# Two spectrum tables instead of three, SiLU's input loaded first in whole pieces, and constants and bias rows on GpSimd

## The chip, the cores and the metric

The kernel runs on one core of a Trainium2 chip. The metric is the device time of one execution in microseconds. The profiled execution is described by its span, from its first instruction to its last.

## The reference, cut to what matters

Two layers of a diffusion backbone are computed for 128 context and 256 latent tokens of width 1024. Each layer is a SwiGLU, a mixing stage and a second SwiGLU, each behind an RMSNorm that is scaled and shifted by a modulation: SiLU(c) times w_mod, nine vectors of 1024 for each layer. The mixing stage has Fourier, Hyena and attention heads side by side. The Hyena heads convolve with long filters, which depend on weights alone; with n = 128 (context) and n = 256 (latent):

```python
hyena_mix(u):                       # u: 768 of the projection's columns, per layer
    v, g1, g2 = split(short_conv(u))
    k = hyena_filters(n, w1, b1, w2, b2, w3, freq, decay)
    z = g1 * fft_long_conv(v, k[:, 0], bias[0])
    return g2 * fft_long_conv(z, k[:, 1], bias[1])

hyena_filters(n, ...):
    h = sin(freq * (feats @ w1 + b1))
    h = sin(freq * (h @ w2 + b2))
    h = (h @ w3).reshape(n, 2, 2, 256) * exp(-t * abs(decay))
    return concat([h[:, 0], 0, reversed(h[1:, 1])])     # 2n long, two directions

fft_long_conv(u, k, bias):
    return irfft(rfft(u, 2n) * rfft(k, 2n))[:n] / (2n) + u * bias
```

## The kernel before

**The work and its order.** Weights are streamed. Each large product runs as three TensorE passes over split operands (w_hi with h_hi, w_hi with h_lo, w_lo with h_hi; lines 589 to 591); ACT makes the high parts (L1058) and VectorE the low parts (L1374). The program is written out for each engine, and each engine runs its own in order; semaphores tie them together. SP issues the large weight loads: the modulation blocks w_m (512 KB each, four slots, L449) and the weight units w_raw (L446). A slot of w_m is loaded again when the matmuls that read it have run (the semaphore mod_used).

**The prologue**, ahead of the first main matmul, has three interleaved threads:

- *Modulation.* ACT applies SiLU to the conditioning (tile csil, L1017). Its load L1005 writes two columns of each 32-column row of csil, eight bytes a piece, 1024 pieces. TensorE multiplies csil with the blocks of w_m: function job_rows, 32 matmuls for four blocks (L598). VectorE copies the rows out (job_copy, L1267), TensorE transposes them (job_turn, L617), and VectorE adds the bias (job_finish, L1316). This is done for two modulation vectors, the scale and the shift of the first norm.
- *Filters.* Two matmuls with a sine behind each (matmuls L664 and L670, range reduction on VectorE L1326 to L1337, Sin on ACT L1022) give f_h. VectorE forms the sum and the difference of the two directions' weights (f_ws, f_wd; L1342, L1343) and the absolute decay (f_dec, L1340), ACT the windows (f_win, six Exp, L1026). TensorE then makes 12 filter outputs of 512 columns (function filters, L638), in five PSUM banks, and VectorE multiplies each by its window into f_s and f_d (filter_tiles, L1354 and L1357). Row 0 of each sequence takes the bias: VectorE's four steps L1362 and four L1365, on one partition; each pair raises the semaphore f_hs.
- *Spectra.* TensorE multiplies f_s and f_d with Fourier matrices (f_cst; function spectrum, L655 for the context, L659 for the latent tokens), ACT copies the results into f_spec (spectrum_copies, L1036), and GpSimd stores them to device memory (spec; L554 to L556). There are three tables of latent and three of context spectra: the real part, the imaginary part, and a second real part for the product with the imaginary part of the data, because frequency 0 and the highest frequency share a row.

TensorE's order around the change is:

```python
            job_turn(1, f_rows[:, 0, :])
            pe.wait_ge(mod_copied.sem, 1)
            job_rows(32, range(MSLOT))
            spectrum(0, range(8))
            job_rows(32, range(MSLOT, KT))
            spectrum(1, range(4))
            pe.wait_ge(mod_ready.sem, 1)
            job_turn(2, f_rows[:, 1, :])
            spectrum(1, range(4, 8))
            pe.wait_ge(f_copied.sem, f_copied.at(DEPTH - 1, 8))
```

ACT issues nine loads at its start, in this order: f_head, f_feat, the conditioning, two of f_w3, f_dec, f_bias, f_neg, f_cst. VectorE waits for five of them at once (f_par_loaded, L1339) between the first and the second range reduction.

**Later**, in each layer, GpSimd loads the constants (cst) and the spectra (spc) back in four pieces each (L573), behind units of the input projection; VectorE waits for all of them ahead of L1593 and uses the spectra in function product (L1622 to L1633).

Of the kernel before, what the change touches and what calls it, by code (L numbers as in the profile page):

```python
# [15 lines left out]
P = 128  # L16
# [18 lines left out]
ORD = 2  # L35
# [78 lines left out]
def _dft(n):  # L114


    t = np.arange(n)[:, None].astype(np.float64)
    f = np.arange(n)[None, :].astype(np.float64)
    w = np.pi / n * t * f
    re, im = np.cos(w), -np.sin(w)  # L120
    im[:, 0] = np.cos(np.pi * t[:, 0])
    fwd = np.concatenate([re, im], axis=1)
    g_re, g_im = 2 * np.cos(w.T), -2 * np.sin(w.T)
    g_re[0] = 1.0
    g_im[0] = np.cos(np.pi * t[:, 0])
    inv = np.concatenate([g_re, g_im], axis=0) / (2 * n) / (2 * n)
    return fwd, inv
# [8 lines left out]
def _filter_dft():  # L136

    def parts(n):
        f = _dft(n)[0]
        re, im = f[:, :n], 2 * f[:, n:]  # L140
        im[:, 0] = 0.0
        ny = re[:, 0:P].copy()
        ny[:, 0] = f[:, n]
        return [re[:, i:i + P] for i in range(0, n, P)] + [im[:, i:i + P] for i in range(0, n, P)] + [ny]
    return np.concatenate([_tiles(np.concatenate(parts(NLAT), axis=1)), np.concatenate(parts(NCTX), axis=1)], axis=1)


def _constants():
# [32 lines left out]
    for i, n in enumerate((NCTX, NLAT)):  # L181
# [46 lines left out]
def build(nc, x_in, c_in, w_mod, vecs, b_mod, w_gu, w_dn, w_in, w_out, consts, feats, tneg, fhead, fpar,  # L228
# [4 lines left out]
    with ctx:  # L233
# [70 lines left out]
        spc = mx("spc", [P, SPEC])  # L304
        z_at = mo[0]
# [32 lines left out]
        f_spec = [at("f_spec0", [P, 8, 512], F32, f_sp0_at), at("f_spec1", [P, 8, 512], F32, f_sp1_at)]  # L338
# [21 lines left out]
        def spectra(t):  # L360

            lat = [t[:, i * 1024:(i + 1) * 1024].rearrange("p (t o c) -> p t o c", t=2, o=ORD) for i in range(3)]
            cx = [t[:, 3072 + i * 512:3584 + i * 512].rearrange("p (t o c) -> p t o c", t=1, o=ORD) for i in range(3)]
            return lat, cx
# [17 lines left out]
        csil_ready, const_ready = S("csil_ready", 0), S("const_ready", 0)  # L382
        coef_ready = S("coef_ready", 6, 1)
# [31 lines left out]
        f_hs, f_copied, f_stored = S("f_hs", 2), S("f_copied", 8), S("f_stored", 48)  # L415
# [123 lines left out]
        def _(pool):  # L539
# [6 lines left out]
            for v in range(2):  # L546
                nc.gpsimd.memset(pick[:, v, v:v + 1], 1.0).then_inc(const_ready.sem, 1)
            nc.gpsimd.affine_select(out=ident[:, :], in_=ident[:, :], compare_op=ALU.not_equal, fill=1.0, base=0,
                                    pattern=[[-1, P]], channel_multiplier=1).then_inc(const_ready.sem, 1)
            for layer in range(0, DEPTH):  # L550
                pool.wait_ge(f_copied.sem, f_copied.at(layer, 8))
# [1283 lines left out]
```

## Time and profile before

| | us |
|---|---|
| median of three runs (lowest, highest) | 1595.73 (1593.76, 1597.06) |
| profiled execution, its own time | 1595.85 |
| span of the profiled execution | 1594.0 |
| busy in the span: PE, PEld | 1534.2, 1441.0 |
| busy in the span: DVE, ACT, POOL | 952.0, 661.3, 16.9 |

PE is TensorE's matmuls, PEld its weight loads, DVE VectorE, POOL GpSimd. SPq, ACTq and POOLq are the same engines where they issue transfers. A float32 matmul runs as two passes, and the trace counts passes. What an idle engine waited for stands in brackets behind a row.

### The profile page before, as it was taken

The numbers are of one execution on the slowest core, as the hardware profiler recorded it, in microseconds if no ns is written. First come the engines' busy times: TensorE is split into PE (matmuls) and PEld (weight loads), VectorE is DVE, ScalarE is ACT, GpSimd is POOL, SyncE is SP. The second block draws the span as 40 slices with busy tenths as digits, with TensorE's granted clock in tenths as the row PEclk, the third lists the DMA queues.
The fourth block names the chain that finished last, engine by engine and source line by source line (L and its number), as shares of the span: only waits on it lengthen the run. The fifth ranks groups of instructions, "written<-read, shape, count | busy, mean of one in ns | idle before, by whom it ended". The sixth has DMA issues, their size and how long they took to land.

```text
span 1594.0 us, 22787 instructions
## 1 busy us (share of the span) xinstructions
PE 1534.2 (96%) x9142; PEld 1441.0 (90%) x9142; DVE 952.0 (60%) x1709; ACT 661.3 (41%) x1114; POOL 16.9 (1%) x40
## 2 busy tenths in 40 slices
PE   5999999999989999999999999999998999999997
PEld 2599999998968899999999999999896789999997
DVE  5378785326585687774347878532658566555433
ACT  2543344324536544344344334432444654444431
POOL 0000000000000000000000000000000000000000
PEclk8999999999999999999999999999999999999998
DMA  7855455555602455434355555555461153333431
GB/s 268 316 211 192 160 191 194 199 182 212 198 2 94 170 207 191 170 123 145 127 177 198 174 178 183 184 186 219 172 213 33 58 178 131 122 121 131 142 124 66
DMA packets 70201, 260.64 MB, mean 164 GB/s; under 512 B 9261, under 2 KB 11598, under 8 KB 69712
## 3 DMA queue, kind: packets, MB, share of 16 engines
q1 hardware_dynamic: 64880, 241.61, 43.9%
q0 software_dynamic: 3264, 15.47, 2.5%
q10 hardware_dynamic: 1952, 2.10, 0.5%
q8 instruction: 73, 1.20, 0.3%
q14 instruction: 32, 0.26, 0.1%
HBM read 251.28 MB, written 6.55 MB: 162 GB/s over the span
## 4 chain that ended last, share of the span: by engine, by line
PE 84%; DVE 10%; ACT 3%; DMA 2%; issue 1%; SPq 0%; ACTq 0%; DVEq 0%
PE bank L589 25%; PE bank L591 25%; PE bank L590 25%; PE bank L598 2%; DVE x L1485 1%; DVE y L1483 1%; DVE h_lo L1424 1%; DVE sb_s L1673 1%; PE bank L659 1%; PE bank L841 1%; PE bank L962 1%; DMA w_raw<-w_gu 1%; DVE w_lo L1374 1%; PE bank L698 1%; PE bank L912 1%
## 5 line engine op out<-in xcount | busy, mean ns | idle before, releaser
L1374 DVE TENSOR_TENSOR w_lo<-w_raw,w_hi 128x1024 fp32r<-128x1024 f32 (+2 forms) x288 | 373.3, 1297 | 427.8 <-ACT w_hi L1058 426.6
L589 PE MATMUL bank<-h_hi,w_hi 128*128 128x386 f32 (+1 forms) x1760 | 602.3, 342 | 10.2 <-DVE h_lo L1424 7.4
L591 PE MATMUL bank<-h_hi,w_lo 128*128 128x386 f32 (+1 forms) x1760 | 596.6, 339 | 0.0
L590 PE MATMUL bank<-h_lo,w_hi 128*128 128x386 f32 (+1 forms) x1760 | 595.9, 339 | 0.0
L1058 ACT ACTIVATE w_hi<-w_raw 128x1024 fp32r<-128x1024 f32 (+2 forms) x288 | 321.8, 1118 | 422.4 <-DMA w_raw<-w_dn 193.9
L589 PEld LDWEIGHTS bank<-h_hi,w_hi 128*128 128x128 f32 x1760 | 332.0, 189 | 24.4 <-DVE h_lo L1424 13.9
L590 PEld LDWEIGHTS bank<-h_lo,w_hi 128*128 128x128 f32 x1760 | 332.7, 189 | 0.0
L591 PEld LDWEIGHTS bank<-h_hi,w_lo 128*128 128x128 f32 x1760 | 332.2, 189 | 0.0
L589 PE MATMUL bank<-hid_hi,w_hi 128*128 128x384 f32 x704 | 237.8, 338 | 0.0
L591 PE MATMUL bank<-hid_hi,w_lo 128*128 128x384 f32 x704 | 236.6, 336 | 0.0
L590 PE MATMUL bank<-hid_lo,w_hi 128*128 128x384 f32 x704 | 236.6, 336 | 0.0
L1112 ACT ACTIVATE sg<-sg,gate_b 128x128 f32<-128x128 f32 (+1 forms) x176 | 71.1, 451 | 162.4 <-DVE sg L1508 162.4
L589 PEld LDWEIGHTS bank<-hid_hi,w_hi 128*128 128x128 f32 x704 | 132.3, 188 | 3.3 <-issue 3.3
L590 PEld LDWEIGHTS bank<-hid_lo,w_hi 128*128 128x128 f32 x704 | 132.4, 188 | 0.0
L591 PEld LDWEIGHTS bank<-hid_hi,w_lo 128*128 128x128 f32 x704 | 132.4, 188 | 0.0
L1281 DVE SCALAR_TENSOR_TENSOR acc<-w_m,csil,acc 128x1024 f32<-128x1024 f32 x84 | 103.7, 1275 | 0.0
L1119 ACT ACTIVATE hid_hi<-hm 128x384 fp32r<-128x384 f32 x88 | 46.4, 527 | 97.8 <-DVE hm L1521 97.8
L1521 DVE SCALAR_TENSOR_TENSOR hm<-hm,up_b,sg 128x128 f32<-128x128 f32 (+1 forms) x176 | 65.8, 415 | 4.9 <-ACT sg L1112 2.1
L598 PE MATMUL bank<-w_m,csil 128*32 128x256 f32 x768 | 55.9, 437 | 11.1 <-ACT csil L1017 7.6
L598 PEld LDWEIGHTS bank<-w_m,csil 128*32 128x32 f32 x768 | 24.5, 122 | 37.1 <-issue 10.7
L1514 DVE COPY up_b<-bank 128x2 f32<-128x2 f32 x88 | 13.5, 154 | 64.1 <-PE bank L591 63.8
L1527 DVE TENSOR_TENSOR hid_lo<-hm,hid_hi 128x384 fp32r<-128x384 f32 x88 | 48.5, 552 | 2.4 <-ACT hid_hi L1119 2.4
(188 smaller groups left out, 1000.3 us busy)
## 6 DMA issues: line engine op xcount, KB each, us to landing
w_raw<-w_gu SPq DMA_DIRECT2D x176, 512.0 KB, 3.5
w_m<-w_mod SPq DMA_DIRECT2D x144, 512.0 KB, 5.4
w_raw<-w_dn SPq DMA_DIRECT2D x64, 704.0 KB, 4.1
w_raw<-w_in SPq DMA_DIRECT2D x26, 512.0 KB, 3.9
w_raw<-w_out SPq DMA_DIRECT2D x16, 512.0 KB, 3.8
cst<-consts POOLq DMA_DIRECT2D x8, 672.0 KB, 8.5
spc<-spec POOLq DMA_DIRECT2D x8, 576.0 KB, 5.3
spec<-f_spec POOLq DMA_DIRECT2D x2, 1280.0 KB, 9.2
```

Source lines behind the costliest of these rows:

```text
L589: mm(out, w_hi[:, wn, c], rhs_hi, start=first, stop=False)
L590: mm(out, w_hi[:, wn, c], rhs_lo, start=False, stop=False)
L591: return mm(out, w_lo[s][:, c], rhs_hi, start=False, stop=last)
L598: last = mm(bank[to][32 * j:32 * j + 32, 0:256], csil[:, kt, :], w_m[:, kt % MSLOT, 256 * j:256 * j + 256], start=kt == 0, stop=kt == KT - 1)
L659: last = mm(bank[o % 5][:, :], f_cst[:, kt * 640 + j * P:kt * 640 + (j + 1) * P], src[:, 1 + kt, :], start=kt == 0, stop=kt == 1)
L1058: A(w_hi[:, unit % HIS, 0:n], w_raw[unit % RAW][:, 0:n], ACT.Copy).then_inc(unit_hi.sem, 1)
L1112: last = A(sg[:, half, c], sg[:, half, c], ACT.Silu, bias=gate_b[:, half, s:s + 1])
L1119: A(hid_hi[:, j, :], hm[:, half, :], ACT.Copy).then_inc(hid_hi_done.sem, 1)
L1281: last = STT(out=acc[:, v, :], in0=w_m[:, kt % MSLOT, :], scalar=csil[:, kt, v:v + 1], in1=acc[:, v, :], op0=ALU.mult, op1=ALU.add)
L1374: TT(w_lo[unit % RAW][:, 0:n], w_raw[unit % RAW][:, 0:n], w_hi[:, unit % HIS, 0:n], ALU.subtract).then_inc(unit_lo.sem, 1)
L1521: last = STT(out=hm[:, half, c], in0=hm[:, half, c], scalar=up_b[:, half, s:s + 1], in1=sg[:, half, c], op0=ALU.add, op1=ALU.mult)
L1527: TT(hid_lo[:, j, :], hm[:, half, :], hid_hi[:, j, :], ALU.subtract).then_inc(hid_lo_done.sem, 1)
```

## The change

The Fourier matrices of the Hyena convolution are taken at frequencies shifted by a half, so that no row is shared by two frequencies. Each spectrum then has two tables, and product uses the real part where it used the second real part. Per layer there are six spectrum outputs (NSP) instead of eight, of 512 columns each; f_cst shrinks from 1664 to 1280 columns, and the spectra are stored by one transfer a layer.

ACT issues the conditioning's load first, into a contiguous place (c_raw, a part of mod that is written later), and SiLU writes from there into csil ahead of the loads of f_w3. GpSimd issues the loads of f_neg, f_dec, f_bias and f_cst behind its fills. It also forms f_ws and f_wd, and does the bias rows in smaller steps. VectorE takes the absolute decay behind the second range reduction.

The diff, without the Fourier matrices' own lines, the tile and semaphore declarations and lines where only a count changes:

```diff
 MIX_COLS = dict(f_lat=1024, f_ctx=256, cs64=256, rope=512, g_lat=1024, g_ctx=256, fn_lat=1024, fn_ctx=256,
-                mask=768, filt=1664)
+                mask=768, filt=1280)
 ROT = HD // 4
 CST = sum(MIX_COLS.values()) - MIX_COLS["filt"]
-SPEC = 3 * 2 * 512 + 3 * 512
+SPEC = 2 * 2 * 512 + 2 * 512
+NSP = SPEC // 512
 
...
 
-            lat = [t[:, i * 1024:(i + 1) * 1024].rearrange("p (t o c) -> p t o c", t=2, o=ORD) for i in range(3)]
-            cx = [t[:, 3072 + i * 512:3584 + i * 512].rearrange("p (t o c) -> p t o c", t=1, o=ORD) for i in range(3)]
+            lat = [t[:, i * 1024:(i + 1) * 1024].rearrange("p (t o c) -> p t o c", t=2, o=ORD) for i in range(2)]
+            cx = [t[:, 2048 + i * 512:2560 + i * 512].rearrange("p (t o c) -> p t o c", t=1, o=ORD) for i in range(2)]
             return lat, cx
...
                                     pattern=[[-1, P]], channel_multiplier=1).then_inc(const_ready.sem, 1)
+            pool.dma_start(f_neg[:, 0:3], tneg).then_inc(f_par_loaded.sem, 16)
+            pool.dma_start(f_dec[:, :, :],
+                           fpar[:, :, FP_DEC:FP_DEC + 512].rearrange("l p v -> p l v")).then_inc(f_par_loaded.sem, 16)
+            pool.dma_start(f_bias[:, :, :],
+                           fpar[:, 0:1, FP_BIAS:FP_BIAS + 512].rearrange("l p v -> p l v")).then_inc(f_par_loaded.sem, 16)
+            pool.dma_start(f_cst[:, :], consts[:, CST:]).then_inc(f_cst_loaded.sem, 16)
+            pool.wait_ge(f_w_loaded.sem, 32)
+            pool.sem_inc(pool_stage.sem, 1)
+            nc.gpsimd.tensor_tensor(f_ws[:, :], f_w3[:, 0, :], f_w3[:, 1, :], ALU.add).then_inc(f_weights.sem, 1)
+            nc.gpsimd.tensor_tensor(f_wd[:, :], f_w3[:, 0, :], f_w3[:, 1, :], ALU.subtract).then_inc(f_weights.sem, 1)
+            for tt in range(2):
+                if tt:
+                    pool.wait_ge(f_hs.sem, 2)
+                else:
+                    pool.wait_ge(f_par_loaded.sem, 48)
+                nc.gpsimd.tensor_scalar(f_bias[0:1, :, :], f_bias[0:1, :, :], (2.0 * NCTX, NLAT / NCTX)[tt], None,
+                                        ALU.mult).then_inc(f_bias_scaled.sem, 1)
+                pool.wait_ge(f_bias_scaled.sem, tt + 1)
+                pool.wait_ge(f_taken.sem, 4 * tt + 4)
+                for l in range(DEPTH):
+                    nc.gpsimd.tensor_tensor(f_d[l][0:1, tt, :], f_d[l][0:1, tt, :], f_bias[0:1, l, :], ALU.add)
+                    nc.gpsimd.tensor_scalar(f_s[l][0:1, tt, :], f_s[l][0:1, tt, :], 0.5, None,
+                                            ALU.mult).then_inc(f_halved.sem, 1)
+                    pool.wait_ge(f_halved.sem, 2 * tt + l + 1)
+                    nc.gpsimd.tensor_tensor(f_s[l][0:1, tt, :], f_s[l][0:1, tt, :], f_d[l][0:1, tt, :],
+                                            ALU.add).then_inc(f_hs.sem, 1)
             for layer in range(0, DEPTH):
-                pool.wait_ge(f_copied.sem, f_copied.at(layer, 8))
+                pool.wait_ge(f_copied.sem, f_copied.at(layer, NSP))
                 pool.sem_inc(pool_stage.sem, 1)
                 sp_ = f_spec[layer][:, :, :].rearrange("p a b -> p (a b)")
-                pool.dma_start(spec[layer, :, 0:2560], sp_[:, 0:2560]).then_inc(f_stored.sem, 16)
-                pool.dma_start(spec[layer, :, 2560:3072], sp_[:, 512:1024]).then_inc(f_stored.sem, 16)
-                pool.dma_start(spec[layer, :, 3072:4608], sp_[:, 2560:4096]).then_inc(f_stored.sem, 16)
-            pool.wait_ge(f_stored.sem, f_stored.at(DEPTH - 1, 48))
+                pool.dma_start(spec[layer, :, :], sp_).then_inc(f_stored.sem, 16)
+            pool.wait_ge(f_stored.sem, f_stored.at(DEPTH - 1, 16))
             pool.sem_inc(pool_stage.sem, 1)
...
                 for i in parts:
-                    o = 12 + 8 * l + i
-                    j = (5, 6, 7, 0, 1, 2, 3, 4)[i]
+                    o = 12 + NSP * l + i
+                    j = (4, 5, 0, 1, 2, 3)[i]
                     bank_free(o)
                     if i == 0:
                         pe.wait_ge(f_cst_loaded.sem, 16)
                         pe.wait_ge(f_hs.sem, l + 1)
-                    if i == 3:
+                    if i == 2:
                         pe.wait_ge(f_hs.sem, 2 + l + 1)
                         pe.wait_ge(f_taken.sem, 12)
-                    src = f_d[l] if j in (2, 3, 6) else f_s[l]
-                    if j >= 5:
-                        last = mm(bank[o % 5][:, :], f_cst[:, 1280 + (j - 5) * P:1280 + (j - 4) * P], src[:, 0, :],
+                    src = f_d[l] if j in (2, 3, 5) else f_s[l]
+                    if j >= 4:
+                        last = mm(bank[o % 5][:, :], f_cst[:, 1024 + (j - 4) * P:1024 + (j - 3) * P], src[:, 0, :],
                                   start=True, stop=True)
                     else:
                         for kt in range(2):
-                            last = mm(bank[o % 5][:, :], f_cst[:, kt * 640 + j * P:kt * 640 + (j + 1) * P],
+                            last = mm(bank[o % 5][:, :], f_cst[:, kt * 512 + j * P:kt * 512 + (j + 1) * P],
                                       src[:, 1 + kt, :], start=kt == 0, stop=kt == 1)
...
             job_rows(32, range(MSLOT))
-            spectrum(0, range(8))
+            spectrum(0, range(NSP))
             job_rows(32, range(MSLOT, KT))
-            spectrum(1, range(4))
+            spectrum(1, range(3))
             pe.wait_ge(mod_ready.sem, 1)
             job_turn(2, f_rows[:, 1, :])
-            spectrum(1, range(4, 8))
-            pe.wait_ge(f_copied.sem, f_copied.at(DEPTH - 1, 8))
+            spectrum(1, range(3, NSP))
+            pe.wait_ge(f_copied.sem, f_copied.at(DEPTH - 1, NSP))
             pe.wait_ge(shift_lo.sem, 1)
...
             act.sem_inc(hid_hi_done.sem, 2)
+            act.dma_start(c_raw, c_in).then_inc(c_loaded.sem, 16)
             act.dma_start(f_head[:, :], fhead).then_inc(f_head_loaded.sem, 16)
             act.dma_start(f_feat[:, :], feats).then_inc(f_head_loaded.sem, 16)
-            act.dma_start(csil[:, :, 0:2], c_in).then_inc(c_loaded.sem, 16)
+            act.wait_ge(c_loaded.sem, 16)
+            A(csil[:, :, 0:2], c_raw, ACT.Silu).then_inc(csil_ready.sem, 1)
             for l in range(DEPTH):
                 r = slice(FW * l, FW * l + FW)
                 act.dma_start(f_w3[r, :, :].rearrange("p a b -> p (a b)"),
-                              fpar[l, r, FP_W3:FP_W3 + 1024]).then_inc(f_par_loaded.sem, 16)
-            act.dma_start(f_dec[:, :, :],
-                          fpar[:, :, FP_DEC:FP_DEC + 512].rearrange("l p v -> p l v")).then_inc(f_par_loaded.sem, 16)
-            act.dma_start(f_bias[:, :, :],
-                          fpar[:, 0:1, FP_BIAS:FP_BIAS + 512].rearrange("l p v -> p l v")).then_inc(f_par_loaded.sem, 16)
-            act.dma_start(f_neg[:, 0:3], tneg).then_inc(f_par_loaded.sem, 16)
-            act.dma_start(f_cst[:, :], consts[:, CST:]).then_inc(f_cst_loaded.sem, 16)
-            act.wait_ge(c_loaded.sem, 16)
-            A(csil[:, :, 0:2], csil[:, :, 0:2], ACT.Silu).then_inc(csil_ready.sem, 1)
-
+                              fpar[l, r, FP_W3:FP_W3 + 1024]).then_inc(f_w_loaded.sem, 16)
 
...
             first_hi(range(4))
-            spectrum_copies(0, range(5))
+            spectrum_copies(0, range(4))
             first_hi(range(4, KT))
-            spectrum_copies(0, range(5, 8))
+            spectrum_copies(0, range(4, NSP))
             act.wait_ge(xsq_added.sem, 1)
             first_square(3)
             hi_part(0, 0)
-            spectrum_copies(1, range(3))
+            spectrum_copies(1, range(2))
             hi_part(0, 1)
-            spectrum_copies(1, range(3, 5))
+            spectrum_copies(1, range(2, 4))
             hi_part(0, 2)
             act.wait_ge(coef_ready.sem, 1)
             A(h_hi[:, :, T:TB], coef_b[:, :, :], ACT.Copy).then_inc(shift_hi.sem, 1)
-            spectrum_copies(1, range(5, 8))
+            spectrum_copies(1, range(4, NSP))
             hi_part(0, 3)
...
                 TS(f_a[:, :], f_a[:, :], 3.1415925, -3.1415925, ALU.min, ALU.max).then_inc(f_arg.sem, 1)
-                if n == 0:
-                    dve.wait_ge(f_par_loaded.sem, 80)
+                if n:
+                    dve.wait_ge(f_par_loaded.sem, 48)
                     STT(out=f_dec[:, :, :], in0=f_dec[:, :, :], scalar=-1.0, in1=f_dec[:, :, :], op0=ALU.mult,
                         op1=ALU.max).then_inc(f_dec_ready.sem, 1)
-                    TT(f_ws[:, :], f_w3[:, 0, :], f_w3[:, 1, :], ALU.add).then_inc(f_weights.sem, 1)
-                    TT(f_wd[:, :], f_w3[:, 0, :], f_w3[:, 1, :], ALU.subtract).then_inc(f_weights.sem, 1)
             job_copy(0, f_rows[:, 0, :])
...
                                ALU.mult).then_inc(f_taken.sem, 1)
-                for l in range(DEPTH if tt < 2 else 0):
-
-                    dve.wait_ge(f_taken.sem, 4 * tt + 4)
-                    STT(out=f_d[l][0:1, tt, :], in0=f_bias[0:1, l, :], scalar=2.0 * (NCTX, NLAT)[tt],
-                        in1=f_d[l][0:1, tt, :], op0=ALU.mult, op1=ALU.add).then_inc(dve_step.sem, 1)
-                    dve.wait_ge(dve_step.sem, ch.at(ch.step()))
-                    STT(out=f_s[l][0:1, tt, :], in0=f_s[l][0:1, tt, :], scalar=0.5, in1=f_d[l][0:1, tt, :],
-                        op0=ALU.mult, op1=ALU.add).then_inc(f_hs.sem, 1)
 
...
                     dve.wait_ge(dve_step.sem, ch.at(ch.step()))
-                    TT(t1, ui, C_, ALU.mult).then_inc(dve_step.sem, 1)
+                    TT(t1, ui, A_, ALU.mult).then_inc(dve_step.sem, 1)
                     dve.wait_ge(dve_step.sem, ch.at(ch.step()))
```

## Rows read from the trace of the kernel before

**Rows 1.** Stages: length, busy PE, PEld, DVE, ACT, POOL, granted clock, DMA share, GB/s
```profile
0.00:68.00 68.00, 51.25 (x245) 20.50 (x246) 36.77 (x68) 30.07 (x53) 4.55 (x18) 0.90 0.77 278
68.00:390.00 322.00, 318.30 (x1978) 307.93 (x1982) 190.85 (x313) 120.58 (x182) 3.29 (x7) 1.00 0.55 193
```

**Rows 2.** Chain that ended last, first 130 us: start, duration, what
```profile
5.52 10.65 DMA f_neg<-tneg
...
33.15 3.78 PE bank L638 x6
36.92 0.62 PE bank L617 x2
...
40.52 2.77 PE bank L655 x6
...
58.45 6.88 PE bank L659 x16
...
66.00 1.93 PE bank L598 x32
```

**Rows 3.** Timeline, first 80 us: start, duration, engine, line, operation
```profile
0.88 0.20 POOL L541 MEMSET ones<- 128x128 f32 x1
...
1.05 0.30 POOL L543 MEMSET csil<- 128x240 f32 x1
...
1.30 0.64 ACTq L1004 DMA_DIRECT2D f_feat<-feats  x1
...
1.69 0.28 POOL L548 TENSOR_SCALAR_AFFINE_SELECT ident<-ident 128x128 f32<-128x128 f32 x1
1.97 0.66 ACTq L1005 DMA_DIRECT2D csil<-c_in  x1
...
3.33 1.64 PE L664 MATMUL bank<-f_feat,f_head 33*128 33x384 f32 x2 [3.33 <-DMA f_feat<-feats]
...
12.26 0.22 ACT L1017 ACTIVATE csil<-csil 128x16 f32<-128x16 f32 x1 [4.50 <-DMA csil<-c_in]
...
18.54 0.67 DVE L1326 TENSOR_SCALAR f_a<-bank,f_head 128x384 f32<-128x384 f32 x1
...
22.20 0.52 ACT L1022 ACTIVATE f_h<-f_a 128x384 f32<-128x384 f32 x1 [9.32 <-DVE f_a L1337]
...
23.01 0.64 PE L598 MATMUL bank<-w_m,csil 128*32 128x256 f32 x8 [0.16 <-DMA w_m<-w_mod]
...
24.04 3.79 ACT L1026 ACTIVATE f_win<-f_dec,f_neg 128x512 f32<-128x512 f32 x6
...
29.78 0.68 DVE L1362 SCALAR_TENSOR_TENSOR f_d<-f_bias,f_d 1x512 f32<-1x512 f32 x1
...
37.56 1.27 DVE L1357 TENSOR_TENSOR f_s<-bank,f_win 128x512 f32<-128x512 f32 x2
...
55.88 0.42 DVE L1267 COPY f_rows<-bank 128x256 f32<-128x256 f32 x1
...
57.64 0.14 PEld L617 LDWEIGHTS bank<-ident,f_rows 128*128 128x128 f32 x1 [0.24 <-issue]
```

**Rows 4.** Stages again; queue of w_m until 9 us: packets, MB, share
```profile
4.00:8.00 4.00, 0.97 (x2) 0.00 (x0) 2.82 (x6) 1.28 (x1) 0.00 (x0) 1.00 0.94 305
...
20.00:24.00 4.00, 3.55 (x30) 0.86 (x28) 2.32 (x5) 1.78 (x2) 0.00 (x0) 0.66 1.07 448
...
q1 hardware_dynamic: 518, 1.93, 60.9%
```

**Rows 5.** Landing of spec, then of spc; timeline of POOL and DVE there
```profile
DMA to landing us min/median/max: 7.9/10.9/12.5
...
DMA to landing us min/median/max: 4.4/5.3/6.0
...
408.58 0.54 POOL L573 DMA_DIRECT2D spc<-spec  x1 [3.71 <-PE bank L591]
...
434.88 1.48 DVE L1593 TENSOR_TENSOR rt<-rt,cst 128x1280 f32<-128x1280 f32 x1
```

More of the change, by code:

```diff
@@ L117, in _dft @@
     t = np.arange(n)[:, None].astype(np.float64)
-    f = np.arange(n)[None, :].astype(np.float64)
+    f = np.arange(n)[None, :].astype(np.float64) + 0.5
     w = np.pi / n * t * f
[L120 to L126, printed above, removed]
+    fwd = np.concatenate([np.cos(w), -np.sin(w)], axis=1)
+    inv = np.concatenate([2 * np.cos(w.T), -2 * np.sin(w.T)], axis=0) / (2 * n) / (2 * n)
     return fwd, inv
@@ L139, in parts @@
         f = _dft(n)[0]
[L140 to L145, printed above, removed]
+        return np.concatenate([f[:, :n], 2 * f[:, n:]], axis=1)
+    return np.concatenate([_tiles(parts(NLAT)), parts(NCTX)], axis=1)
 def _constants():
@@ L304, in build @@
         spc = mx("spc", [P, SPEC])
+        mo[0] += 64
         z_at = mo[0]
@@ L337, in build @@
         f_d = [f_d0, fx("f_d1", [P, 3, 512])]
-        f_spec = [at("f_spec0", [P, 8, 512], F32, f_sp0_at), at("f_spec1", [P, 8, 512], F32, f_sp1_at)]
+        f_spec = [at("f_spec0", [P, NSP, 512], F32, f_sp0_at), at("f_spec1", [P, NSP, 512], F32, f_sp1_at)]
         f_cst, f_neg = fx("f_cst", [P, MIX_COLS["filt"]]), fx("f_neg", [P, 4])
@@ L382, in build @@
         csil_ready, const_ready = S("csil_ready", 0), S("const_ready", 0)
+        c_raw = mod[:, DEPTH - 1, 0:2 * KT].rearrange("p (k s) -> p k s", s=2)
         coef_ready = S("coef_ready", 6, 1)
@@ L414, in build @@
         f_weights, f_win_done, f_out, f_taken = S("f_weights", 0), S("f_win_done", 1), S("f_out", 0), S("f_taken", 6)
-        f_hs, f_copied, f_stored = S("f_hs", 2), S("f_copied", 8), S("f_stored", 48)
+        f_w_loaded = S("f_w_loaded", 0)
+        f_bias_scaled, f_halved = S("f_bias_scaled", 0), S("f_halved", 0)
+        f_hs, f_copied, f_stored = S("f_hs", 2), S("f_copied", NSP), S("f_stored", 16)
         coef_a0, shift_hi, shift_lo = S("coef_a0", 0), S("shift_hi", 0), S("shift_lo", 0)
@@ L1031, in spectrum_copies @@
                 for i in parts:
-                    o, j = 12 + 8 * l + i, (5, 6, 7, 0, 1, 2, 3, 4)[i]
+                    o, j = 12 + NSP * l + i, (4, 5, 0, 1, 2, 3)[i]
                     act.wait_ge(f_out.sem, o + 1)
@@ L1117, in tile_steps @@
                     if layer == n == j == 0:
-                        act.wait_ge(f_stored.sem, f_stored.at(DEPTH - 1, 48))
+                        act.wait_ge(f_stored.sem, f_stored.at(DEPTH - 1, 16))
                     A(hid_hi[:, j, :], hm[:, half, :], ACT.Copy).then_inc(hid_hi_done.sem, 1)
@@ L1608, in product @@
                 def product(o_, st):
-                    A_, B_, C_ = [t[:, :, o_, :] for t in spectra(spc)[st]]
+                    A_, B_ = [t[:, :, o_, :] for t in spectra(spc)[st]]
                     nt_ = 2 - st
```

## The prediction

> **What bounds the kernel now.** I read the table of stages first. From 68 to 390 us TensorE is busy for 318.30 of 322.00 us at a granted clock of 1.00; in the first 68 us it is busy for 51.25 only, at 0.90 [rows 1]. All that the change touches lies in those 68 us, but for the spectrum tables that each layer loads back. So the question is how far the first main matmul (L589, behind the modulation matmuls that end at 67.93) moves, and whether anything later gives it back.
>
> Then the chain that ended last, inside this stretch [rows 2]. Call the first spectrum matmul (L655, at 40.52) T0. Ahead of T0 the chain waits for the small load f_neg (10.65 us, until 16.17), runs through the second sine and the Exp windows, and then through a ping-pong of filter matmuls and VectorE products until 36.92; a transpose of 0.62 and 32 modulation matmuls of 2.98 bring it to T0. After T0 it is TensorE nearly alone: five groups of 52 spectrum passes, the first six in 2.77 us, the last 16 in 6.88, so 0.43 us each, with modulation matmuls between them and 1.93 us more of these at the end.
>
> The timeline shows why the front is late [rows 3]: SiLU's input lets SiLU start only at 12.26, and the first modulation matmuls wait for SiLU, although w_m's queue had moved 1.93 MB by 9 us [rows 4]. w_m's four slots are reloaded as they are used, so the second four blocks land late too: the last of their matmuls start at 23.01 and end at 23.65.
>
> **The change, part by part.** Times are the profiled execution's own: span 1594.0, device time 1595.85, so 1.85 lies outside the span; the median of the runs, 1595.73, is 0.12 below it.
>
> *SiLU's input first, in whole pieces.* Nearest rows: f_feat, issued at 1.30, let its matmul start at 3.33 (2.0 us); the old load, in 1024 pieces of 8 bytes, took 10.3 from its issue at 1.97. The new one, 128 pieces of 64 bytes issued near 0.9, resembles f_feat, so I take 2.0. ACT issues three loads until about 2.6, loads its table (1.3, as between sine and windows) and runs SiLU (0.22): ready at 4.1 instead of 12.48. f_head and f_feat go 0.6 us later, and so does the first sine, which is still done when the first four modulation blocks are.
>
> *Modulation.* Those blocks can now be used as they land, until about 10, and the second filter matmul follows at 11. Each used slot is reloaded at once, so the last of the eight is set by bytes: 4.19 MB of w_m, 0.15 of vec and bmod, 0.18 of f_head and f_feat, 0.52 each of f_w3 and f_dec, 0.655 of f_cst: 6.2 MB from about 2.3 us on. At 305 GB/s, as between 4 and 8 us, that is until 22.6; at 448, as between 20 and 24, until 16.1 [rows 4]. I take 390, nearer the upper, since the 1024 small pieces that shared the queues are gone: 18.2, and with the last matmuls 19.0. The filters start there, 4.6 us sooner than at 23.65.
>
> *VectorE before the filters.* f_dec's wait stands behind the second argument now, and f_ws and f_wd leave for GpSimd. Argument two takes 3.66 us (18.54 to 22.20): 11.9 to 15.5. Sine 0.52, table 1.3, windows 3.79: all ready at 21.1, the first layer's at 19.2. f_neg, f_dec and f_bias must have landed by 15.5. GpSimd's transfers of before landed 4.4 us (a piece of spc) to 12.5 us (a store of spec) after issue [rows 5]; issued from 2.0 to 3.8, these land between 6.4 and 16.3: covered, but for 0.8 us at worst. f_w3, issued by ACT behind SiLU at 4.2 to 5.6, lands between 7.6 (2.0 us) and 16.3 (f_neg's 10.65); two sums by GpSimd add 2.4: 10.0 to 18.7, before 19.0.
>
> *Filters.* Eight bias steps of 0.68 leave VectorE, where they held the products back. TensorE then sets the pace: 24 passes of 0.437 are 10.5 us, until 29.5; VectorE's last eleven products, two in 1.27, run from 21.1 to 28.1, under it. Transpose 0.62, modulation 1.93 at the full clock: T0 at 32.0, 8.5 us sooner. The granted clock was 0.66 from 20 to 24 us, when TensorE worked in bursts [rows 4], and is 1.00 where it works on [rows 1]. Six filter passes between waits took 3.78 us, 0.63 each [rows 2]: wholly at that pace the filters cost 15.1, 4.6 us more. TensorE no longer stands between filters, so I take the full clock but for the first few passes: 1.0 us back.
>
> *Spectra.* Two tables instead of three: per layer two context outputs of one matmul and four latent ones of two, 10 matmuls instead of 13, so 40 passes instead of 52: 12 × 0.43 = 5.2 us off the chain. ACT and VectorE could take over: f_rows was copied by 56.30 and its transpose's weights were loaded at 57.64, 1.3 us of cover. TensorE loses eight passes ahead of that (3.5 us), ACT two copies (1.2), and the coefficients come 1.2 us earlier against T0, as VectorE has no products left then. That leaves about nothing: 0.3 us lost.
>
> *Bias rows on GpSimd.* TensorE's third spectrum output waits for the third f_hs. Behind the fourth product (23.1) GpSimd has ten instructions up to it. Its rows: fills of 128 and 240 elements took 0.20 and 0.30, 0.9 ns an element and 0.09 fixed; a select that reads 128 took 0.28, so a read costs 0.63 ns more [rows 3]. That makes 0.86 for one input of 512, 1.18 for two, 1.6 for the 1024 of the rescale, and with 0.2 for the waits in each layer's three: 3 × 3.42 + 1.6 = 11.8, done at 34.9. Needed at T0 and 4 passes, 33.7: a stall of 1.2. At the fill's pace (0.55 each) it is done by 30; at twice my values at 46.7, a stall of 13. I take 1.2, the rows' own slope. Behind GpSimd's waits stand only its stores of the tables, which ACT asks for much later.
>
> GpSimd is the choice that the Trainium skill speaks against: "GPSIMD Engine Reference", section "Engine selection", puts two-input elementwise work on VectorE because GpSimd is about twice as slow. By that an addition is 1.36 (twice 0.68), and the stall 2.3 instead of 1.2; no run so far shows such an addition.
>
> *Tables loaded back.* Pieces of 384 KB instead of 576. The last of layer 0 was issued at 408.58 and pieces landed in 6.0 us at most, by 415; the first VectorE work behind the wait for them started at 434.88 [rows 5]. With 20 us of cover nothing is gained.
>
> **Sum.** −8.5 + 1.0 − 5.2 + 0.3 + 1.2 = −11.2. Span 1582.8, time 1584.6.
>
> **The rivals.**
> *A, the front gives less.* The bytes come at 305 GB/s, or the clock stays low through the filters: 4 to 6 us of the 8.5 are lost. For: 305 was the rate of that very stretch. Against: the small pieces stood in it. Time about 1590.
> *B, the bias chain is the new wait.* GpSimd at 1.5 times my values: 5.9 us later, 1590.5. For: no two-input row of GpSimd exists, and VectorE is busy on the same memory. Against: its short rows are quick.
> *C, slower.* The same place at another price: to end 3.2 us above before, the third f_hs must come at 33.7 + 12.4 (the gains without the stall) + 3.2 = 49.3: ten instructions in 26.2 us, 2.6 each. At 3 us each the time is 1602.9. GpSimd's longest row is 0.30, so this is unlikely.
> *D, the change does less than it says.* Something that I don't see binds the front, and only part of the 5.2 of the spectra is left: 1593. The chain speaks against it: the passes follow each other without a gap.
> *E, more.* No clock loss, no stall, w_m at 448 GB/s: 10.6 and 5.2 us, time 1580.
>
> **How the numbers follow.** Mine, 1582 to 1588, 0.50; A 0.17; B 0.10; E 0.13; D 0.06; C 0.04. The prediction is 1584.6. From 1579 to 1592 lie mine, A, B and most of E: 0.86. Within 0.2% (3.2 us, about what a measurement of this kernel can tell from no change) is D; faster 0.90, same 0.06, slower 0.04.
>
> **What would show it.** SiLU at about 4, modulation matmuls that follow landings from 5 on, Exp windows from 17.3, filters from 19, T0 near 33, 40 spectrum passes, the first main matmul near 56.7 instead of 67.9, and the same stage lengths behind it. Wrong would be: a third spectrum output that waits long for GpSimd, filters still paced by VectorE or at the lower clock, a wait for w_m between the spectra, or later stages that change by more than a microsecond.

## The result, and the profile after

| | before | after |
|---|---|---|
| median of 20 runs each (lowest, highest), us | 1595.67 (1592.72, 1597.31) | 1597.67 (1596.03, 1599.95) |
| ratio, 95% interval | | 1.0018 [1.0012, 1.0024] |
| span of the profiled execution | 1594.0 | 1595.2 |

The kernel became 2 us slower, where 11 us faster was forecast. In the profiles the whole difference lies ahead of the first main matmul. The stages of the kernel after the change (called after from here on), cut at that matmul (columns as in [rows 1]):

```profile
0.00:69.39 69.39, 46.74 (x233) 17.92 (x233) 34.13 (x58) 28.05 (x49) 30.39 (x34) 0.93 0.71 259
69.39:1595.20 1525.81, 1482.43 (x8898) 1420.07 (x8898) 915.94 (x1641) 629.90 (x1061) 12.14 (x22) 0.99 0.45 157
```

Before, the prologue ended at 67.93 [rows 2], and 1526.07 followed it. So the prologue is 1.46 us longer and the rest the same. GpSimd (the fifth busy column) works 30.39 us in the prologue, where it had 4.55 in 68 us [rows 1].

The chain that ended last in after, inside the prologue:

```profile
2.90 12.23 DMA w_m<-w_mod
15.17 1.08 PE bank L617 x8
16.25 1.59 PE bank L689 x2
17.87 0.69 DVE f_a L1338
...
18.98 1.08 DVE f_k L1343
...
22.25 0.52 ACT f_h L1034
...
28.65 5.13 PE bank L657 x11
33.78 0.37 PE bank L636 x2
34.15 1.86 PE bank L617 x32
36.02 1.91 PE bank L674 x4
37.93 8.47 issue
46.40 8.92 PE bank L678 x16
...
57.27 11.43 DMA w_m<-w_mod
68.75 0.64 PE bank L617 x8
```

Against [rows 2]: the wait for f_neg is gone from the front, and a wait for w_m's fourth block stands there instead. T0, the first spectrum matmul, is at 36.02 and not 40.52. Then TensorE stands still for 8.47 us behind four passes. The chain calls this "issue", which only says that it found no releaser. GpSimd's timeline suggests one, because its instruction at 45.05 ends at 46.30, 0.1 us before TensorE goes on; the first two experiments test it:

```profile
16.83 3.00 POOL L560 TENSOR_SCALAR f_bias<-f_bias 1x1024 f32<-1x1024 f32 x1
29.95 1.26 POOL L565 TENSOR_TENSOR f_d<-f_d,f_bias 1x512 f32<-1x512 f32 x1 [10.12 <-DVE f_d L1364]
31.18 1.48 POOL L566 TENSOR_SCALAR f_s<-f_s 1x512 f32<-1x512 f32 x1
32.74 1.26 POOL L569 TENSOR_TENSOR f_s<-f_s,f_d 1x512 f32<-1x512 f32 x1
...
38.19 2.76 POOL L560 TENSOR_SCALAR f_bias<-f_bias 1x1024 f32<-1x1024 f32 x1
41.04 1.77 POOL L565 TENSOR_TENSOR f_d<-f_d,f_bias 1x512 f32<-1x512 f32 x1
42.78 2.19 POOL L566 TENSOR_SCALAR f_s<-f_s 1x512 f32<-1x512 f32 x1
45.05 1.25 POOL L569 TENSOR_TENSOR f_s<-f_s,f_d 1x512 f32<-1x512 f32 x1
```

The ten instructions from 29.79 (the fourth product's end) to 46.30, 16.51 us, are those of the forecast's bias chain, and the last raises f_hs for the third time. Behind the wait the granted clock is low, and 16 passes take 8.92 us where [rows 2] has 6.88. Stages there:

```profile
44.00:48.00 4.00, 1.60 (x2) 0.83 (x3) 0.00 (x0) 0.00 (x0) 3.92 (x4) 0.50 0.32 129
48.00:52.00 4.00, 4.00 (x8) 1.67 (x7) 0.00 (x0) 0.67 (x2) 2.24 (x2) 0.74 0.00 0
52.00:56.00 4.00, 4.00 (x24) 1.63 (x26) 2.76 (x8) 4.00 (x11) 0.00 (x0) 1.00 0.00 0
```

The sum, after against before, in us: T0 −4.5, the wait +8.5, the low clock behind it +2.0, twelve passes fewer −5.2, and the last modulation matmuls, which wait for w_m (2.52 from first to end instead of 1.93), +0.6. Together that is +1.4. (The x32 of a group of modulation matmuls are passes: 16 float32 matmuls for four blocks.)

The front, on TensorE's timeline of after:

```profile
6.33 1.64 PE L683 MATMUL bank<-f_feat,f_head 33*128 33x384 f32 x2 [6.33 <-DMA f_feat<-feats]
7.90 1.93 PE L617 MATMUL bank<-w_m,csil 128*32 128x256 f32 x16
12.26 1.08 PE L617 MATMUL bank<-w_m,csil 128*32 128x256 f32 x8 [2.42 <-DMA w_m<-w_mod]
15.17 1.08 PE L617 MATMUL bank<-w_m,csil 128*32 128x256 f32 x8 [1.83 <-DMA w_m<-w_mod]
```

SiLU runs at 3.75 (12.26 before), yet the fourth block is used only at 15.17, and the second sine still starts at 22.25 (22.20 in [rows 3]). The DMA engines were not idle: from 4 to 20 us they moved 380, 288, 344 and 416 GB/s by stages of 4 us.

### The profile page after: what moved, and what is told of

Same layout as the page of the kernel before. It is cut to its first block, busy times and chain, and to the rows that moved or that the text cites. A ratio compares the mean times of both kernels' runs of the same rounds, so it can differ in the third digit from the quotient of the medians.

```text
span 1595.2 us, 22764 instructions
## 1 busy us (share of the span) xinstructions
PE 1529.2 (96%) x9130; PEld 1438.0 (90%) x9130; DVE 950.1 (60%) x1699; ACT 657.9 (41%) x1110; POOL 42.5 (3%) x56
## 3 DMA queue, kind: packets, MB, share of 16 engines
q8 instruction: 72, 1.18, 0.3%
## 4 chain that ended last, share of the span: by engine, by line
PE 83%; DVE 10%; ACT 2%; DMA 2%; issue 2%; SPq 0%; PEldq 0%; DVEq 0%
PE bank L608 25%; PE bank L610 25%; PE bank L609 25%; DMA w_m<-w_mod 1%; DVE x L1487 1%; PE bank L617 1%; DVE y L1485 1%; DVE h_lo L1426 1%; DVE sb_s L1675 1%; PE bank L860 1%; DVE w_lo L1376 1%; PE bank L981 1%; PE bank L931 1%; PE bank L717 1%; ACT w_hi L1070 1%
```

## The experiments

Two questions stand: whether the wait for GpSimd is the loss (theory W) or something else ends as late when it is gone (rival F), and why the front gave nothing (theory Q: the loads that were brought forward share the DMA engines with w_m's blocks). Every profile's first main matmul is given, since the rest of the run is not changed; it took 1524.9 to 1527.9 us over these profiles, so a gain in the prologue shows in the span to about 1.5 us. There is one profile of each kernel. Ratios are to the kernel before, measured beside each experiment.

**Bias steps back on VectorE** (after, else unchanged).

```diff
-            for tt in range(2):
...
+                for l in range(DEPTH if tt < 2 else 0):
+                    dve.wait_ge(f_taken.sem, 4 * tt + 4)
+                    STT(out=f_d[l][0:1, tt, :], in0=f_bias[0:1, l, :], scalar=2.0 * (NCTX, NLAT)[tt],
+                        in1=f_d[l][0:1, tt, :], op0=ALU.mult, op1=ALU.add).then_inc(dve_step.sem, 1)
...
```

> The changed kernel with one part undone: the eight bias steps run on VectorE again, as before the change. Theory W (the third spectrum output waits for GpSimd's bias chain, 8.5 us, and the lower clock behind that wait costs 2 more): the wait is gone, the filters take about 5 us longer as VectorE holds them back, the first spectrum matmul comes at 40 to 41 instead of 36.0, and the first main matmul at 63 to 64.5 instead of 69.4: about 1591 to 1592.5. Rival F (what the front lost is lost anyway, and the wait only makes it seen): the first main matmul stays at 68 to 70 and the time at 1597.

Measured: 1590.59 us (1587.52 to 1592.83), ratio 0.9967 [0.9954, 0.998]; first main matmul at 61.32. The chain has no wait for f_hs any more, and the end of the prologue waits for w_m. T0 is at 37.2, ahead of the expected 40 to 41: the filters take 1.3 us longer than in after, not 5.

```profile
34.98 0.37 PE bank L620 x2
35.34 1.91 PE bank L601 x32
...
49.03 11.61 DMA w_m<-w_mod
60.68 0.64 PE bank L601 x8
```

W holds; the loss was the chain on GpSimd. Moving it there gained T0 1.2 us and cost 9.3 behind it (the wait and the slow passes, 10.5, less some small waits that this kernel has itself). VectorE's work behind T0 is quick again without that chain: h_lo took 4.59 in after and takes 2.73 here.

```profile
36.23 4.59 DVE L1426 SCALAR_TENSOR_TENSOR h_lo<-x,coef_a,h_hi 128x128 fp32r<-128x128 f32 x8 [0.96 <-ACT h_hi L1054]
...
40.78 2.73 DVE L1418 SCALAR_TENSOR_TENSOR h_lo<-x,coef_a,h_hi 128x128 fp32r<-128x128 f32 x8 [0.96 <-ACT h_hi L1038]
```

The first line is from after, the second from this kernel. It also shows what the filters take with the bias steps on VectorE and a granted clock of 1.00. Stages there:

```profile
28.00:32.00 4.00, 2.32 (x6) 0.88 (x6) 3.90 (x8) 1.54 (x3) 0.00 (x0) 1.00 0.71 289
32.00:36.00 4.00, 3.34 (x24) 1.55 (x28) 3.93 (x8) 0.00 (x0) 0.00 (x0) 1.00 0.00 0
```

From the first filter matmul to the transposes it takes 12.2 us (22.75 to 34.91), and 2.2 from there to T0. Before took 13.3 and 3.6 (23.58, 36.85, 40.45), and after 10.9 and 2.2, both at a lower granted clock (the column before the last two). First the three stages of before, then two of after:

```profile
28.00:32.00 4.00, 3.26 (x6) 1.09 (x6) 3.90 (x7) 2.04 (x3) 0.00 (x0) 0.69 0.96 392
32.00:36.00 4.00, 2.85 (x6) 1.61 (x6) 3.93 (x7) 0.00 (x0) 0.00 (x0) 0.50 0.01 4
36.00:40.00 4.00, 4.00 (x32) 1.56 (x34) 3.97 (x8) 0.00 (x0) 0.00 (x0) 0.53 0.06 15
...
28.00:32.00 4.00, 3.35 (x9) 2.19 (x11) 4.00 (x7) 2.07 (x3) 2.06 (x2) 0.70 0.71 286
32.00:36.00 4.00, 4.00 (x40) 1.57 (x38) 3.18 (x7) 0.69 (x2) 3.92 (x4) 0.88 0.08 10
```

**Two additions a row** (after; both rescales ahead of the filters into a second tile f_b2, the halving done in VectorE's product by a scalar that is 0.5 on partition 0).

```diff
+                nc.gpsimd.tensor_scalar(f_b2[0:1, tt, :, :], f_bias[0:1, :, :], 2.0 * (NCTX, NLAT)[tt], None,
...
-                    nc.gpsimd.tensor_scalar(f_s[l][0:1, tt, :], f_s[l][0:1, tt, :], 0.5, None,
-                                            ALU.mult).then_inc(f_halved.sem, 1)
...
+                            STT(out=f_s[l][:, tt, :], in0=bank[o % 5][:, :], scalar=f_neg[:, 3:4],
+                                in1=f_win[:, l, tt, :], op0=ALU.mult, op1=ALU.mult).then_inc(f_taken.sem, 1)
```

> The changed kernel with a shorter chain on GpSimd: the halving of the row is done by VectorE's own product (a scalar for each partition, 0.5 on partition 0), both rescaled bias rows are made ahead, and GpSimd does two additions for each row instead of two additions and a multiplication. Theory W: the third f_hs comes 6 additions of 1.3 us behind the fourth product, at 37.6 instead of 46.3, just when TensorE asks for it; the first main matmul at 59 to 61.5 and the time at 1587.5 to 1590. Rival F: 1595 or more.

Measured: 1587.94 us (1587.59 to 1589.12), 0.9955 [0.994, 0.997]; first main matmul at 60.70. Additions of 1.26 to 1.33 follow each other from 30.80, the third f_hs is there at 38.5 (six additions, 7.7 us, for ten instructions and 16.51 us), and TensorE goes through at a granted clock of 1.00:

```profile
37.64 1.91 PE bank L675 x4
39.55 6.87 PE bank L679 x16
```

So the wait and the low clock behind it go together, and GpSimd keeps up here with the two additions alone. It does so narrowly: in the kernel with the late store below, whose T0 is 2.2 us sooner, TensorE waits 0.76 for it.

**Only the rescales ahead** (after; the halving stays).

```diff
-                nc.gpsimd.tensor_scalar(f_bias[0:1, :, :], f_bias[0:1, :, :], (2.0 * NCTX, NLAT / NCTX)[tt], None,
+                nc.gpsimd.tensor_scalar(f_b2[0:1, tt, :, :], f_bias[0:1, :, :], 2.0 * (NCTX, NLAT)[tt], None,
```

> The changed kernel with the two rescales of the bias made ahead of the products on GpSimd, into two tiles; halving and additions stay on GpSimd in the chain. Theory W, by its rows: one instruction of 2.8 us leaves the chain of 16.6, so the third f_hs comes at 43.3 to 43.6 instead of 46.3, the wait is 5.5 to 6 us instead of 8.5, and the time 1593.5 to 1595. If the wait were for something else, 1597.

Measured: 1595.77 us (1592.57 to 1597.69), 0.9999 [0.999, 1.0009]. The chain:

```profile
38.44 5.72 issue
44.16 10.03 PE bank L677 x16
```

The wait shrank by 2.75, the length of one rescale (2.76), as expected. But the passes behind it took 10.03, at granted clocks of 0.50 (44 to 48) and 0.74 (48 to 52): a shorter wait did not shorten what the clock costs behind it, and the first main matmul came at 67.99. This profile is of one of the kernel's slowest runs (1597.51); the median lies 0.8 above the expected range.

**Two tables only** (before, with the shifted Fourier matrices and six outputs a layer, nothing moved).

```diff
-    f = np.arange(n)[None, :].astype(np.float64)
+    f = np.arange(n)[None, :].astype(np.float64) + 0.5
...
+NSP = SPEC // 512
```

> The kernel before with the two spectrum tables alone; the loads, SiLU and the bias steps are as before. If the 12 passes are on the chain, as the forecast has it: first spectrum matmul at 40.5 as before, 40 passes, no wait but for up to 1 us of w_m at the end; first main matmul at 62.7 to 64, time 1590.5 to 1592. If ACT, VectorE or the loads of w_m take the chain over: 1593.5 or more.

Measured: 1590.89 us (1589.41 to 1593.12), 0.9972 [0.9962, 0.9982]; first main matmul at 62.23, 5.7 sooner than before. Of this 1.6 is T0 (38.9), with a granted clock of 1.00 through the filters of this profile; behind T0 it is 4.1, the 5.2 of the passes less a wait of 0.7 for VectorE's last products and some tenths. The medians give 4.7. So the spectra by themselves give most of what the forecast gave them.

**SiLU's input first only** (before, with the conditioning's load first and whole).

```diff
+            act.dma_start(c_raw, c_in).then_inc(c_loaded.sem, 16)
...
-            act.dma_start(csil[:, :, 0:2], c_in).then_inc(c_loaded.sem, 16)
+            act.wait_ge(c_loaded.sem, 16)
+            A(csil[:, :, 0:2], c_raw, ACT.Silu).then_inc(csil_ready.sem, 1)
```

> The kernel before with one part of the change alone: SiLU's input loaded first in whole pieces and SiLU ahead of the other loads; all loads stay on ACT's queue, bias steps on VectorE, three tables. If the first modulation matmuls were the front's limit, as the forecast had it: filters from 19, the first main matmul at 62 to 64, about 1591. Theory Q (the bytes ahead of the filters and the wait for f_neg and the argument set the front, and the early blocks only come into competition with the other loads): second sine between 20 and 22.5, first main matmul between 66 and 68.5, time 1594 to 1596.5.

Measured: 1593.49 us (1591.38 to 1596.66), 0.9991 [0.9982, 1.0000]; first main matmul at 64.09 in the profile. The fourth block is used at 13.31, sooner than with GpSimd's loads beside it (15.17), but f_neg lands at 15.02 and VectorE's second argument waits for that, so the sine starts at 21.06, and w_m's last matmuls at 21.72. Even with SiLU at 3.74 the filters start at 22.74, 0.8 us sooner than before, where the forecast had 19.0. T0 (36.5) gained more, 4.0, because this profile had a granted clock of 1.00 through the filters; it is a run at the low end of the kernel's times. By the medians the whole edit is worth 1.8 us, and the interval reaches 1.

**f_w3, f_dec and f_cst held back** until the fourth block has landed (after).

```diff
+            pool.wait_ge(mod_landed[3].sem, 16)
+            pool.dma_start(f_dec[:, :, :],
...
+                if not l:
+                    act.wait_ge(mod_landed[3].sem, 16)
```

> The changed kernel with the loads of f_w3, f_dec and f_cst held until the fourth block of w_m has landed, nothing else. Theory Q (these loads, brought forward, share the transfer engines with the first w_m blocks, and the fourth block at 15.2 us holds the second filter matmul): the four blocks land by about 10, the second sine starts at 17 to 18 instead of 22.25, the fourth product comes 4 to 5 us sooner, GpSimd's chain is as long as it was, and all of it moves up by 4 to 5 us: 1592.5 to 1594. Rival (the blocks are late because the queue itself starts slowly): second sine at 21 or later, 1596 or more.

Measured: 1598.23 us (1596.23 to 1601.0), 1.0018 [1.0009, 1.0028]; first main matmul at 69.89. TensorE's timeline:

```profile
7.74 3.73 PE L618 MATMUL bank<-w_m,csil 128*32 128x256 f32 x32
12.17 1.65 PE L690 MATMUL bank<-f_h,f_head 128*128 128x384 f32 x2 [0.70 <-ACT f_h L1037]
...
21.22 1.08 PE L618 MATMUL bank<-w_m,csil 128*32 128x256 f32 x8 [3.81 <-DMA w_m<-w_mod]
24.00 1.08 PE L618 MATMUL bank<-w_m,csil 128*32 128x256 f32 x8 [1.70 <-DMA w_m<-w_mod]
```

The first four blocks now run without a break, and the second sine comes at 17.53 instead of 22.25, which is Q's mechanism. But the bytes held back land in front of the second four blocks, whose last matmuls move from 21.61 to 24.00. The order of the loads only chooses what is late.

**Half of w_m's first eight blocks** (after; one run).

```diff
-                load_mod(w_mod[0, 1, kt], kt)
+                sp.dma_start(w_m[:, kt % MSLOT, 0:512], w_mod[0, 1, kt][:, 0:512]).then_inc(mod_landed[kt % MSLOT].sem, 16)
...
+            nc.vector.memset(w_m[:, :, 512:1024], 0.0).then_inc(half_clear.sem, 1)
```

> The changed kernel with the first eight blocks of w_m loaded by half (their columns from 512 on are zero, so half of the first modulation vector is left out): 2.1 MB less ahead of the filters, all instructions of TensorE the same. Theory Q (bytes on the shared transfer engines set the front): the fourth block lands at 9 to 11 instead of 15.2, the second sine comes at 16.5 to 18.5 instead of 22.25, and with it the fourth product and GpSimd's chain 4 to 5 us sooner; the first main matmul at 64 to 66. Rival (a chain of waits sets it, whatever the bytes): second sine at 21 or later.

Measured: 1594.21 us; the fourth block is used at 12.46, the second sine at 19.09, T0 at 31.83, the first main matmul at 66.04. With 2.1 MB fewer the second sine comes 3.2 us and T0 4.2 us sooner. The fourth block and the sine lie somewhat behind the expected places, the first main matmul at the edge of the expected range. Half of w_m's bytes brought the fourth block forward by 2.7 us only, from 15.17: bytes are a large part of the front, not all of it.

**The first layer's table stored with the second's** (the two additions, and GpSimd's store waits for the last copy), to see what the end of the prologue waits for.

```diff
-                pool.wait_ge(f_copied.sem, f_copied.at(layer, NSP))
+                pool.wait_ge(f_copied.sem, f_copied.at(DEPTH - 1, NSP))
```

> The kernel of e2 (two additions on GpSimd), with the first layer's table stored together with the second's, when both are copied. Theory S (in e2 the last block of modulation ahead of the first main matmul waits for w_m, whose load shares the engines with that store): the wait of 0.6 us goes and the first main matmul comes 0.6 to 1 us sooner than in e2, at about 60; the stores still land ahead of their use. Rival: the block is late by itself, and nothing changes.

Measured: 1588.24 us (1587.69 to 1589.64), 0.9958 [0.9943, 0.9972]; first main matmul at 58.69 and not 60.70. The last modulation matmuls, at 56.75, run without the wait for w_m, which accounts for 0.6 of the 2.0. The rest is T0, which came 2.2 us sooner in this profile with a granted clock of 1.00 through the filters (0.53 and 0.61 from 28 to 36 with the two additions), less the 0.76 that TensorE then waits for GpSimd. In the times this and the kernel with the two additions can't be told apart.

**f_cst also held** until the eighth block (added to the last).

```diff
+            pool.wait_ge(mod_landed[3].sem, 32)
```

> The kernel of e7, with the load of f_cst (640 KB) also held until the eighth block of w_m has landed. If bytes ahead of the filters set the front: the w_m blocks, f_w3 and f_dec land 1 to 2 us sooner, the Exp windows and the filters start 1 to 2 us sooner, and the first main matmul comes at 58 to 59.5, time 1585.5 to 1587. If the queues share out otherwise, no change against e7.

Measured: 1586.97 us (1585.94 to 1589.28), 0.995 [0.9935, 0.9965]; first main matmul at 59.52. The sine came 1.3 us sooner (21.23 against 22.49), but not by the bytes: the fourth block was used at 14.86 (14.63 without the edit). GpSimd, held by its wait, no longer rescaled beside VectorE's second argument, whose f_k took 0.36 instead of 1.13 and whose next three steps 1.74 instead of 2.45. GpSimd's sums f_ws and f_wd slid behind the wait as well and now ran beside VectorE's f_dec:

```profile
21.12 4.01 DVE L1354 SCALAR_TENSOR_TENSOR f_dec<-f_dec 128x1024 f32<-128x1024 f32 x1
...
21.54 1.28 POOL L558 TENSOR_TENSOR f_ws<-f_w 128x512 f32<-128x512 f32 x1
...
22.77 1.27 POOL L559 TENSOR_TENSOR f_wd<-f_w 128x512 f32<-128x512 f32 x1
```

f_dec took 4.01 instead of 1.22, and the windows waited for it: the gain was given back, and in the times this kernel can't be told from the one without the edit.

**The rescales on ACT**, between the two sines (added to the late store). Theory P: GpSimd's rescale is what slows VectorE's second argument.

```diff
+                if n == 0:
+                    act.wait_ge(f_par_loaded.sem, 48)
+                    for tt in range(2):
+                        A(f_b2[0:1, tt, :, :], f_bias[0:1, :, :], ACT.Copy,
+                          scale=2.0 * (NCTX, NLAT)[tt]).then_inc(f_bias_scaled.sem, 1)
```

> The kernel of e7, with the two rescales of the bias moved from GpSimd to ACT, which is idle between the two sines. Theory P (GpSimd's work slows VectorE's on the same memory: in e7 one range step took 1.13 us instead of 0.36 and three others 2.45 instead of 1.74 while GpSimd rescaled): VectorE's steps of the second argument take 0.36 and 1.74 again, the second sine comes 1.4 us sooner against its matmul, and the first main matmul at 57 to 58, time 1586 to 1587.5. Rival (those steps waited for something else): they stay slow.

Measured: 1586.69 us (1586.23 to 1587.12), 0.9954 [0.9938, 0.9971]; first main matmul at 57.70. VectorE's timeline:

```profile
18.46 0.36 DVE L1343 TENSOR_SCALAR f_k<-f_a 128x384 f32<-128x384 f32 x1
18.86 0.36 DVE L1345 TENSOR_SCALAR f_k<-f_k 128x384 f32<-128x384 f32 x1
19.25 1.74 DVE L1348 SCALAR_TENSOR_TENSOR f_a<-f_k,f_a 128x384 f32<-128x384 f32 x3
```

In after and in the kernel that this one starts from, the second f_k took 1.07 and 1.13 beside the rescale. P holds, by the trace; in the times this kernel and the one with the late store can't be told apart. This version beats before by 7.1 us in the medians of its runs (1593.79 for before there). After is 2.0 above its own before, so this version is about 9 us better than after.

## Why the prediction was wrong

Its first main matmul was to come at 56.7 and came at 69.39, 12.7 later. By its own terms:

- **Bias rows on GpSimd: the step that failed.** Ten instructions were priced from the slope of a fill and a select, 0.86 for one input, 1.18 for two and 1.6 for the rescale, 11.8 with the waits. They took 16.51. The additions were nearly right (1.26); the one-input halvings and the rescale took 1.48 to 2.19 and 2.76. About 1.2 of the excess is two instructions that ran beside VectorE's sq (an addition of 1.77, a halving of 2.19). A fill and a select of 128 elements are other operations, and no row of before held this one. The stall became 8.5 instead of 1.2: 4.7 from the price, and 2.5 because the chain started 8.1 us ahead of the need and not 10.6. With the price alone the stall would have been 5.9. That is rival B's place, at 1.4 times the values where B had 1.5 and a stall of 7.1. Rival C's 2.6 us an instruction was never reached (mean 1.65), and its end came about only because the front's gain, which its condition counted on, did not come. Taking the chain away (first experiment) or shortening it (second) is worth 7.0 and 9.7 us against after, each taken against its own runs of before. The forecast also set the need at 33.7, from a T0 of 32.0, although its own 1.0 for the clock puts T0 at 33; with that its stall would have been 0.2.
- The Trainium skill, "GPSIMD Engine Reference", section "Engine selection", calls GpSimd about twice as slow for two inputs; the trace agrees, 1.26 where VectorE's sums f_ws and f_wd took 0.68. The same section puts one-input work near line rate; here it was the dearer one, 1.48 for the same 512, and the measurement decides. So the stall of 2.3 by that page was also far too small.
- **The clock behind the wait** was no term. It cost 2.0, and goes with the wait (second experiment).
- **Modulation: the second step that failed.** The filters were to start at 19.0, and started at 22.8 (23.6 before). SiLU's input landed as forecast (SiLU done at 4.0 against 4.1). But the blocks were not there "as they land, until about 10": the fourth was used at 15.17. The forecast took the time of the eighth block from all the bytes at 390 GB/s from 2.3 us on, and the fourth block's from none. Up to 4 us the DMA engines moved 51 GB/s (118 before), and then 357 on average until 20; and the loads that GpSimd now issues from 2.2 us on go beside w_m. w_m's queue had moved 1.47 MB by 9 us, where [rows 4] has 1.93. That sharing is a large part of this, and SiLU a small one, is what the three experiments on the loads show: SiLU alone brings the filters 0.8 us forward, another order only chooses what is late, and half of w_m's bytes gain 3. This is rival A's outcome at its lower edge: T0 came at 36.0 and not 32.0, so 4.0 of the 8.5 were lost.
- **VectorE before the filters.** The argument was freed of the wait for f_neg, but got the fourth block's, at 15.17, in its place. From the second filter matmul to the sine the forecast had 4.5 us, and it took 6.0: 0.7 is GpSimd's rescale beside it (5.3 without, last experiment), and 0.7 is the matmul itself, 1.6 where before had 0.9. Sine and windows took 5.6 as forecast, but were ready at 27.9 and not 21.1, 5.0 us behind the filters' start instead of 2.1. So the fourth product came 7.0 us behind that start and not 4.1, and with it GpSimd's chain.
- **Filters.** The size was right: 10.9 from the first filter matmul to the transposes, where 10.5 and 1.0 for the low clock were forecast, and 13.3 before. The reason was right in part. The forecast read the clock from 20 to 24 us, but before's filters themselves ran at 0.69 and 0.50, and its modulation matmuls ahead of T0 at 0.53. With the bias steps still on VectorE and a clock of 1.00 three experiments (first, fourth and fifth) took 11.5 to 12.2, so about 1.1 to 1.8 of before's 13.3 is its clock. After had 0.70 and 0.88 in its own filters; without the eight steps and at 1.00 the kernel with the late store took 10.1, so at the same clock the eight steps held the filters by about 1.5 to 2.1. Of T0's gain of 4.5, 0.8 is the earlier start, 2.4 the filters (steps and clock together), and 1.4 the matmuls behind them, that is before's low clock. Whether every run of before has that low clock, one profile can't tell; the fifth experiment, whose profile gained 3.8 us and whose median 1.8, suggests that it can differ between runs of one kernel.
- **Spectra.** The size was right: 40 passes, 5.2 us, of which the two tables by themselves kept 4.1 in the profile and 4.7 by the medians (fourth experiment). The loss forecast from ACT or VectorE does not show in after, where the wait for GpSimd would hide one, nor with the two additions. Missed: 0.6 at the end, where w_m's last block waits. Before had no such wait: its last modulation matmuls run in 1.93 [rows 2]. Storing the table later removes it, which speaks for store and w_m sharing the engines; but the kernel with two tables only stores its first table at the same point, behind the first layer's last copy, and has no such wait, so the store is not the whole cause.
- **Tables loaded back, and the later stages.** Right: the rest of the run is the same to 0.3 us.

What stays open: how much of the front beyond the bytes is the start (51 GB/s in the first 4 us) and how much the spread of landings over the queues. Open too is what TensorE's pace in the front follows: at a granted clock that reads 1.00 the first four filter passes took 2.05, 1.97 and 1.84 us in the first, fourth and fifth experiments, and 1.13 in before and after.

## What to carry to other kernels

A step that goes to an engine which has no row of that operation should be priced over the whole span up to the point where it decides, and the change is worth making only in a version that holds at the dear end of the price: here six additions ahead of the deciding point held, to within 0.8 us, and ten instructions with halvings and a rescale did not. A load that is started sooner takes its bytes from those beside it, so the forecast has to name the block that the next step waits for and count what lands before that block, not before the last. And a long stall of the matmul engine can cost more than its length: behind 5.7 to 9.5 us of waiting the next 16 passes took 8.9 to 10.0 us here, and 6.9 without a wait.

## What the runs showed of the hardware

- GpSimd's one-input product with a constant took 1.48 us for 512 float32 elements and 2.8 to 3.0 for 1024, and its two-input addition 1.26 for 512, whether on 1 partition or on 128 (f_ws, 1.26).
- GpSimd and VectorE slow each other. VectorE's f_k took 1.07 instead of 0.36 beside the rescale, f_dec 4.01 instead of 1.22 beside two additions, h_lo and sq 4.59 and 2.88 (before 2.74 and 2.01) beside the bias chain; GpSimd's addition then took 1.77 and its halving 2.19. Taking GpSimd's work away brought each back: f_k to 0.36 (last experiment), h_lo and sq to 2.73 and 2.01 (first experiment). The Trainium skill, "GPSIMD Engine Reference", section "Specifications", names contention with VectorE's work in a two-port performance mode or with two inputs from SBUF; the trace agrees for f_dec, h_lo and sq, which have two, and f_k reads one tile, for which no run here shows the mode. In the rows f_k ends 0.2 us behind the rescale (20.05 and 19.83) and f_dec 1.1 behind f_wd (25.13 and 24.04), as if VectorE's instruction were held until GpSimd's ended. With the two additions, though, the second f_k took 1.07 (19.77 to 20.84) and ended while GpSimd rescaled until 22.35, so how the two share stays open.
- After a wait of 8.47 or 5.72 us TensorE's granted clock read 0.50 and 0.74 in the two stages of 4 us from 44 on (0.50 is the lower of its two levels, 1.2 of 2.4 GHz), and 16 passes took 8.92 and 10.03 instead of 6.87. After a wait of 0.76 us (late store) they took 7.11, at 1.00.
